# Linear attention's decay levels from small to large, the small ones in four 32-column tiles, two large ones as exact blocks

**Profiler page.** The page is one execution under the profiler, slowest core; times in us unless marked ns, Lnnn a source line. Parts: engine busy times, 40 slices in busy tenths (PEclk is TensorE's granted clock), DMA queues, the critical chain, the costliest instruction groups (busy, mean ns, idle before and its releaser), DMA issues.

```text
span 1695.0 us, 23237 instructions
## 1 busy us (share of the span) xinstructions
PE 1638.8 (97%) x8653; PEld 1391.0 (82%) x8653; DVE 1049.7 (62%) x1462; ACT 784.3 (46%) x1089; POOL 18.8 (1%) x47
## 2 busy tenths in 40 slices
PE   7999999989999999989998999999999999999998
PEld 7999899777678978878877888888788888888787
DVE  4988997768555758865665644444544444554543
ACT  4346655435334655453654454444433344444332
POOL 3000000001000000000000000000000000000000
PEclk9999999999999999999999999999999999999999
DMA  8565446654663633346543455555555555555553
GB/s 280 181 188 169 134 147 230 201 184 132 223 227 103 189 111 125 100 149 248 171 153 125 154 194 199 184 187 196 176 194 190 189 196 195 180 195 188 183 192 105
DMA packets 167618, 299.42 MB, mean 177 GB/s; under 512 B 5651, under 2 KB 41281, under 8 KB 167024
## 3 DMA queue, kind: packets, MB, share of 16 engines
q1 hardware_dynamic: 166816, 298.05, 52.8%
q0 software_dynamic: 720, 0.25, 0.1%
HBM read 296.18 MB, written 2.10 MB: 176 GB/s over the span
## 4 chain that ended last, share of the span: by engine, by line
PE 91%; DVE 4%; ACT 2%; issue 2%; DMA 1%; DVEq 0%; SPq 0%; ACTq 0%
PE ps_g L360 24%; PE ps_g L362 24%; PE ps_g L361 24%; PE ps_g L382 4%; PE ps_g L383 4%; PE ps_g L384 4%; PE ps_m L286 2%; DVE lo L401 1%; DMA raw<-in_w_in_dram 1%; ACT hi L393 1%; PE ps_m L1086 1%; PE ps_m L1028 0%; PE ps_m L832 0%; PE ps_m L970 0%; PE ps_m L951 0%
## 5 line engine op out<-in xcount | busy, mean ns | idle before, releaser
L401 DVE TENSOR_TENSOR lo<-raw,hi 128x1024 fp32r<-128x1024 f32 (+3 forms) x552 | 652.9, 1185 | 540.7 <-ACT hi L393 532.9
L393 ACT CAST hi<-raw 128x1024 fp32r<-128x1024 f32 (+3 forms) x552 | 562.8, 1021 | 757.4 <-PE ps_g L362 649.4
L360 PE MATMUL ps_g<-hi,aH 128*128 128x512 f32 (+3 forms) x1376 | 535.4, 389 | 3.1 <-DVE aL L1885 1.8
L362 PE MATMUL ps_g<-hi,aL 128*128 128x512 f32 (+3 forms) x1376 | 524.0, 381 | 0.0
L361 PE MATMUL ps_g<-lo,aH 128*128 128x512 f32 (+3 forms) x1376 | 523.9, 381 | 0.0
L360 PEld LDWEIGHTS ps_g<-hi,aH 128*128 128x128 f32 x1376 | 262.5, 191 | 54.6 <-issue 5.9
L362 PEld LDWEIGHTS ps_g<-hi,aL 128*128 128x128 f32 x1376 | 261.7, 190 | 49.6
L361 PEld LDWEIGHTS ps_g<-lo,aH 128*128 128x128 f32 x1376 | 262.2, 191 | 46.5 <-issue 0.5
L382 PE MATMUL ps_g<-aH,hi 128*128 128x256 f32 x512 | 147.7, 289 | 3.5 <-DVE lo L401 3.5
L383 PE MATMUL ps_g<-aL,hi 128*128 128x256 f32 x512 | 145.6, 284 | 0.0
L384 PE MATMUL ps_g<-aH,lo 128*128 128x256 f32 x512 | 145.5, 284 | 0.0
(11 more groups left out here) (381 smaller groups left out, 1318.1 us busy)
## 6 DMA issues: line engine op xcount, KB each, us to landing
raw<-in_w_gu_dram SPq DMA_DIRECT2D x88, 1024.0 KB, 5.0
raw<-in_w_in_dram SPq DMA_DIRECT2D x60, 1024.0 KB, 5.0
raw<-in_w_down_dram SPq DMA_DIRECT2D x44, 1024.0 KB, 5.0
raw<-in_w_out_dram SPq DMA_DIRECT2D x32, 1024.0 KB, 5.1
raw<-in_w_in_dram SPq DMA_DIRECT2D x44, 512.0 KB, 4.9
raw<-in_w_ck_dram SPq DMA_DIRECT2D x8, 1024.0 KB, 5.4
raw<-in_w_cv_dram SPq DMA_DIRECT2D x8, 1024.0 KB, 6.6
raw<-in_w_cq_dram SPq DMA_DIRECT2D x4, 1024.0 KB, 5.5
```

The source lines that it names most:

```text
L360: pe.matmul(dst, xh, wh, start=first, stop=False)
L362: last = pe.matmul(dst, xl, wh, start=False, stop=final)
L393: act.copy(step_view(hi, s), raw_view(s)).then_inc(s_hi, 1)
L401: dve.tensor_tensor(step_view(lo, s), raw_view(s), step_view(hi, s).bitcast(F32), ALU.subtract).then_inc(s_lo, 1)
```

**Timings so far.**

- time, median of 3: 1696.66 us (1695.35 to 1697.65)
- profiled execution, its own time / its span: 1696.92 us / 1695.0 us
- granted TensorE clock, mean: 0.989
- PE busy: 1638.8 us, 97%
- DVE busy: 1049.7 us, 62%
- ACT busy: 784.3 us, 46%
- chain that ended last: PE 91%, DVE 4%, ACT 2%, issue 2%, DMA 1%
- ... of which the levels' line, L1086: 1%

**Task.**

```python
def gla_mixer(q, k, v, log_a):          # chunks of 64 tokens
    ...
    def step(S, inp):
        qc, kc, vc, ac = inp
        b = jnp.cumsum(ac, axis=2)
        decay = jnp.exp(jnp.where(causal, b[:, :, :, None, :] - b[:, :, None, :, :], -jnp.inf))
        attn = jnp.einsum('bhid,bhjd,bhijd->bhij', qc, kc, decay)
        o = (jnp.einsum('bhij,bhjv->bhiv', attn, vc)
             + jnp.einsum('bhid,bhdv->bhiv', qc * jnp.exp(b), S))
        ...
```

**Patch.** The loop now runs from L = 1 to L = 64. Level 0 (the diagonal) and the five levels with L = 1 to 16 lie inside blocks of 32 tokens: of each tile only the four diagonal 32x32 blocks are multiplied, one in each column tile, and they are taken with small masks into the compact `s32`. ScalarE places `s32` in `sT` with four copies. The levels L = 32 and L = 64 are multiplied as exact blocks and copied without a mask; L = 128 stays as it was. The two token tiles of a level share one bank, and consecutive levels alternate between two banks; each level has one signal for both tiles. The hunks for the declaration of the semaphore `s_gB` and of `SMALL = 5` are left out.

```diff
@@ -191,7 +192,8 @@
         dist2 = const("dist2", [P, 3 * P])
         distc = const("distc", [P, TT, 16])
         visc = const("visc", [P, TT])
-        lmask = const("lmask", [P, LEVELS + 1, P], U8)
+        lmask = const("lmask", [P, SMALL + 1, 32], U8)
+        s32 = const("s32", [P, TT, GH, 32])
         bgate = const("bgate", [P, 24])
         stat = const("stat", [P, 64])
         bnst = const("bnst", [P, TT, 4, 6])
@@ -1065,30 +1068,47 @@
                 unit_end(last)
 
             def level_products(i):
-
+                bank = ps_m[2 + i % 2]
                 if i == 0:
                     pe.wait_ge(s_t2c, t2[0])
                     pe.wait_ge(s_yn2, 2 * QH)
                     pe.wait_ge(s_pTc2, 2 * QH)
                 else:
                     pe.wait_ge(s_gQ, i)
-                for h in range(TT if i < 8 else 1):
-                    if i >= 1:
-                        pe.wait_ge(s_gS, 2 * i + h)
+                if i >= 2:
+                    pe.wait_ge(s_gS, i)
+                ops = QK[i % 2]
+                if i <= SMALL:
+                    for h in range(TT):
+                        for g_ in range(GH):
+                            for q in range(4):
+                                at = h * P + 32 * q
+                                if i == 0:
+                                    l_, r_ = klT[:, g_, at:at + 32], qlT[:, g_, at:at + 32]
+                                else:
+                                    l_ = r_ = ops[:, g_ * T + at:g_ * T + at + 32]
+                                o = (h * GH + g_) * 32
+                                last = pe.matmul(bank[32 * q:32 * q + 32, o:o + 32], l_, r_, start=True, stop=True,
+                                                 tile_position=(0, 32 * q))
+                elif i < 8:
+                    L = 2 ** (i - 1)
+                    for h in range(TT):
+                        for g_ in range(GH):
+                            for b in range(0, P, 2 * L):
+                                at = g_ * T + h * P + b
+                                o = (h * GH + g_) * L
+                                last = pe.matmul(bank[b:b + L, o:o + L], ops[:, at:at + L], ops[:, at + L:at + 2 * L],
+                                                 start=True, stop=True, tile_position=(0, b))
+                else:
                     for g_ in range(GH):
-                        o = g_ * T + h * P
-                        if i == 0:
-                            l_, r_ = klT[:, g_, h * P:(h + 1) * P], qlT[:, g_, h * P:(h + 1) * P]
-                        elif i < 8:
-                            l_ = r_ = QK[i % 2][:, o:o + P]
-                        else:
-                            l_, r_ = QK[i % 2][:, g_ * T:g_ * T + P], QK[i % 2][:, g_ * T + P:(g_ + 1) * T]
-                        last = pe.matmul(ps_m[2 + h][:, g_ * P:(g_ + 1) * P], l_, r_, start=True, stop=True)
-                    last.then_inc(s_gP, 1)
+                        last = pe.matmul(bank[:, g_ * P:(g_ + 1) * P], ops[:, g_ * T:g_ * T + P],
+                                         ops[:, g_ * T + P:(g_ + 1) * T], start=True, stop=True)
+                last.then_inc(s_gP, 1)
 
             def gla_out(i):
                 t, hp = divmod(i, 2)
-                pe.wait_ge(s_gS, 18)
+                pe.wait_ge(s_gS, 10)
+                pe.wait_ge(s_gB, 1)
                 if i >= 2:
                     pe.wait_ge(s_goc, i - 1)
                     pe.wait_ge(s_gsq, i - 1)
@@ -1502,6 +1522,13 @@
             def level_exp(i):
                 act.wait_ge(s_gE, i)
                 act.activation(E[i % 2][:], E[i % 2][:], ACT.Exp, scale=1.0 / 16.0).then_inc(s_gX, 1)
+
+            def place_blocks():
+                act.wait_ge(s_gS, SMALL + 2)
+                for q in range(4):
+                    b = slice(32 * q, 32 * q + 32)
+                    last = act.copy(sT[b, 0:TT, :, b], s32[b])
+                last.then_inc(s_gB, 1)
 
             def log_sigmoid(part):
                 if part == 0:
@@ -1622,6 +1649,8 @@
                         log_sigmoid((21, 23, 26).index(i))
                     if i >= 32 and i <= 46 and i % 2 == 0:
                         level_exp((i - 30) // 2)
+                    if i == 45:
+                        place_blocks()
                     if 32 <= i < 40:
                         nsa_squares(2 * (i - 32))
                         nsa_squares(2 * (i - 32) + 1)
@@ -1778,9 +1807,11 @@
                 for l in range(LEVELS + 1):
                     last = dve.tensor_scalar(ge[:, l, :], xorf[:], float(2 ** l), None, ALU.is_ge)
                 link(last)
-                for l in range(LEVELS):
-                    dve.tensor_tensor(lmask[:, l, :], ge[:, l, :], ge[:, l + 1, :], ALU.subtract)
-                link(dve.tensor_copy(lmask[:, LEVELS, :], ident[:]))
+                for q in range(4):
+                    b = slice(32 * q, 32 * q + 32)
+                    dve.tensor_tensor(lmask[b, 0:SMALL, :], ge[b, 0:SMALL, b], ge[b, 1:SMALL + 1, b], ALU.subtract)
+                    last = dve.tensor_copy(lmask[b, SMALL, :], ident[b, b])
+                link(last)
 
             def evac_gate(j):
                 g = G[f"ag{j}"]
@@ -2216,7 +2247,7 @@
                 return ap.rearrange("p (m two l) -> p m two l", two=2, l=L)
 
             def level_size(i):
-                return 2 ** (LEVELS - i) if i < 8 else 128
+                return 2 ** (i - 1)
 
             def level_diff(i):
                 L = level_size(i)
@@ -2230,26 +2261,33 @@
                 L = level_size(i)
                 dve.wait_ge(s_gX, i)
                 if i >= 3:
-                    dve.wait_ge(s_gP, 2 * (i - 1))
+                    dve.wait_ge(s_gP, i - 1)
                 e_, o_ = halves(E[i % 2][:], L), halves(QK[i % 2][:], L)
                 dve.tensor_tensor(o_[:, :, 0, :], e_[:, :, 0, :], halves(kf, L)[:, :, 0, :], ALU.mult)
                 dve.tensor_tensor(o_[:, :, 1, :], e_[:, :, 1, :], halves(qf, L)[:, :, 1, :], ALU.mult).then_inc(s_gQ, 1)
 
             def level_take(i):
-                for h in range(TT if i < 8 else 1):
-                    dve.wait_ge(s_gP, 2 * i + h + 1)
-                    src = ps_m[2 + h][:].rearrange("p (g q) -> p g q", g=GH)
-                    if i == 8:
-                        dve.tensor_copy(sT[:, 2], src).then_inc(s_gS, 1)
-                    else:
-                        l = LEVELS if i == 0 else LEVELS - i
-                        dve.wait_ge(s_gS, 2 * i + h + 1)
-                        dve.copy_predicated(sT[:, h], lmask[:, l, :].unsqueeze(1).to_broadcast([P, GH, P]), src
-                                            ).then_inc(s_gS, 1)
+                dve.wait_ge(s_gP, i + 1)
+                bank = ps_m[2 + i % 2]
+                if i <= SMALL:
+                    dve.wait_ge(s_gS, i + 1)
+                    l = SMALL if i == 0 else i - 1
+                    dve.copy_predicated(s32[:].rearrange("p h g q -> p (h g) q"),
+                                        lmask[:, l, :].unsqueeze(1).to_broadcast([P, TT * GH, 32]),
+                                        bank[:, 0:T].rearrange("p (x q) -> p x q", q=32)).then_inc(s_gS, 1)
+                elif i < 8:
+                    L = level_size(i)
+                    for b in range(0, P, 2 * L):
+                        last = dve.tensor_copy(sT[b:b + L, 0:TT, :, b + L:b + 2 * L],
+                                               bank[b:b + L, 0:TT * GH * L].rearrange("p (h g q) -> p h g q", h=TT, g=GH))
+                    last.then_inc(s_gS, 1)
+                else:
+                    dve.tensor_copy(sT[:, 2], bank[:].rearrange("p (g q) -> p g q", g=GH)).then_inc(s_gS, 1)
 
             keep_up(lq1 + 31)
             dve.wait_ge(s_t2c, 19)
             level_diff(1)
+            dve.memset(s32[:], 0.0)
             dve.memset(sT[:], 0.0).then_inc(s_gS, 1)
             dve.wait_ge(s_gS, 1)
             level_take(0)
```

More of the change, by code:

```diff
@@ L71 @@
 LEVELS = 7
+SMALL = 5
 KIB = 1024
@@ L611, in stack_kernel @@
         s_gS = sem("level_scores_taken")
+        s_gB = sem("blocks_of_32_placed")
         s_go = sem("gla_out")
```

**After the run.** Change in run time: -0.35%.

The changed kernel takes 1690.49 us (median of 20 runs, 1684.49 to 1696.14) against 1697.54 us (median of 20, 1690.09 to 1702.97) for the kernel before, measured beside it. The ratio is 0.9965 with a 95% interval of 0.9952 to 0.9978: faster by 5.9 us, between 3.7 and 8.1. The two medians themselves lie 7.05 us apart; the ratio on record isn't the ratio of the medians (0.9958), but that lies inside its interval. Single runs of one kernel lie up to 13 us apart, so a single time says little here.

What follows compares the result with a forecast made beforehand. The prediction took TensorE's hold by each level's burst as the bound: six small levels plus 5.5 us, less 0.2 and 0.5 for large blocks and 0.9 of waiting, given as plus 3.5, so 1700.0 us, range 1694.5 to 1705.5.

Steps and rivals of the forecast that it cites:

- TensorE sets the pace there: Between about 657 and 720 us TensorE paces the kernel, waiting only 0.9 us for level operands; VectorE's 11.8 us of copies are off the path.
- a small level gets 0.6 to 1.6 us dearer: On TensorE, 64 records at 0.03 to 0.046 us make a small level 2.3 to 3.3 us; six levels likely add 5.5.
- Entering and leaving the tiled records: Transition into and out of column-tiled records on TensorE, put at 0.35 us a burst from the convolution's column-tiled sums.
- The way to the other side: On TensorE, four column tiles run at once, records under 0.02 us: about 1693.5 us; faster by over 0.2% got 0.12.
- The large blocks: TensorE's bursts for the blocks of 32 and 64 were to save 0.2 and about 0.5 us.
- The wait of 0.9 us for level operands: TensorE's wait between about 657 and 720 us; VectorE's smaller masked copies should give back at most 0.9 us.
- ScalarE has time for the placing: Placing the small blocks on ScalarE was to cost little, as ScalarE has time in the stretch of the levels.
- The sum, plus 3.5 us: Whole kernel: plus 5.5 us for six levels, less 0.2, 0.5 and 0.9, given as plus 3.5 or so, close to 0.2%.

**Why the prediction was wrong.**

The forecast was 1700.0 us, between 1694.5 and 1705.5, with 0.12 for faster. The kernel became faster, 1690.49 against 1697.54 us, below the whole range. The main cause is the bursts of the linear attention's levels on TensorE (one burst is all products of one level): each of the six small levels (the diagonal and L = 1 to 16) holds it for 0.78 us instead of 1.70, which with the blocks of 32 and 64 makes 7.0 us, and the stretch of the levels (from the last projection product ahead of the first level to the first product of the GLA output) got 7.19 us shorter. With the full 128x128 products put back in the small levels alone, the stretch was 4.45 us longer than in the changed kernel and the median 1695.48 us.

- **TensorE sets the pace there, and a burst's hold is what counts.** Right. The time followed the bursts; with some 4.5 us of masked copies put back on VectorE the kernel still took 1692.7 us, and the stretch grew by only 1.3 us.
- **A TensorE record (two for each matmul) of 128*32 weights with 32 streamed columns costs between 0.03 and 0.046 us, so a small level gets 0.6 to 1.6 us dearer.** This is the step that failed, and it turned the sign. The record costs 0.009 us, and the level gets 0.92 us cheaper: on six levels minus 5.5 us where plus 5.5 stood in the sum. The 0.046 us came from records that stream 256 columns in four column tiles. It was rightly called a bound, but the lower end of 0.03 came from no row. The price rises with the streamed columns, by less than in proportion: 0.009 us at 32, 0.027 at 128 (measured by widening the products), 0.046 at 256. Scaling by 32 / 256 would have given 0.006 us.
- **Entering and leaving the tiled records costs 0.35 us a burst.** Too high. The first tiled record starts 0.09 us later after a full one than the next full one would (0.32 instead of 0.23 us), and the next full one starts about 0.13 us after the last tiled one: 0.22 us.
- **The way to the other side: the tiles truly run at once, a record takes under 0.02 us.** This happened, and more: the record took 0.009 us and the burst 0.78 us, where this way had a burst of 1.5 us and a time of 1693.5 us. That time lay outside the stated range, whose lower end was 1694.5 us, though a faster kernel was given a chance of 0.12. With all small products in one column tile a record cost 0.032 us, with the four in turn 0.009; the block of 32, which alternates between two tiles, shows (0.70 - 0.20) / 31 = 0.016. With all of them in one tile the stretch was 63.87 us long against 63.34 before the change, so there the change would have gained nothing. By the Trainium skill, page TensorEngine Tiling (Array Packing), Key Properties, different tiles can load weights and multiply in parallel, and the trace agrees. The same page, Instruction Overhead, gives some 60 cycles of overhead to each matmul on trn2, which at 2.4 GHz (the granted clock was 1.00 in this stretch) would be 0.025 us a record and 1.6 us a burst, an estimate from that page; records in four column tiles cost 0.009 us here, and the measurement decides.
- **The large blocks save 0.2 and 0.5 us.** 0.98 and 0.54. The block of 32 has two column tiles in turn and was priced too high like the small levels; the block of 64 came out as forecast.
- **The wait of 0.9 us for level operands goes away.** It stayed at 0.9, since TensorE's shorter bursts also take away the time in which VectorE gets ahead. With the full products and the short copies it was 0.0, with the short bursts and two more masked copies in each small level 2.2 us. So VectorE's lighter work isn't the main gain, but it protects 1.3 us of it.
- **ScalarE has time for the placing.** Right: four copies, 1.6 us, and no new wait of TensorE in the stretch.
- **The sum, plus 3.5 us.** Its own terms, 5.5 less 0.2, 0.5 and 0.9, give plus 3.9; the slip is small beside the 11 us by which the term of the small levels was off.

What stays open: the timed gain of 5.9 us (3.7 to 8.1) is compatible with the 7.0 us of the bursts but does not fix it. The profiled executions differ by 4.4 us, as the changed one lost 3.1 us to a lower granted clock between 873.88 and 905 us; among runs of the same mean clock the changed kernel is 5.0 to 7.7 us faster. Why the granted clock differs between runs of one kernel is not shown. The order of the levels and the single signal were never changed alone; with the full products back, they and VectorE's short copies kept at most 1.2 us of the stretch's gain.

**What to carry to other kernels.**

Where only diagonal blocks of a product are used, small blocks in several column tiles can beat the one full product though they are four times as many instructions: count their price in streamed columns and tiles in use, not in instructions. They have to go to different tiles in turn: in one tile the same products were dearer than the full one, 2.23 against 1.70 us a burst. Take the price from a burst with the same number of streamed columns, or scale it down by them; a bound from 256 columns tells nothing of the sign at 32. And when the pacing engine's bursts shrink, the engine that feeds it has to shed work as well, or part of the gain becomes waiting.

**What the runs showed of the hardware.**

- Four records in four column tiles, fp32 with 128 rows: 0.036 us for 32 streamed columns, 0.107 us for 128, 0.184 us for 256 (four times the distance of starts).
- With 32 streamed columns, a record costs 0.032 us in one column tile, 0.016 in two in turn, 0.009 in four.
- The block of 64 lies in one column tile of 64 columns, as its only 64x64 product of each head and token tile starts at column 0. Its 16 records take 1.15 us, (1.15 - 0.22) / 15 = 0.062 us each (0.22 us is the median length of one). So in one tile, fp32, a record costs 0.032 us for 32 columns of weights and 32 streamed, 0.062 for 64 and 64, and (1.95 - 0.28) / 15 = 0.11 for 128 and 128; which of the two sizes sets it, these rows do not separate. The block of 64 gets no overlap of tiles, and its burst holds TensorE for 1.16 us, longer than the 0.78 us of a small level with four times the records. Two tiles of 64 in turn were not tried.
- Runs of one kernel scatter by up to 13 us, and the slowest have the lowest mean granted clock: in the changed kernel 1695.88 us at 0.985 and 1686.05 us at 0.992, means of two runs each.
